# Expert weights fetched in long runs, with gate and up read at a stride of four

**Profile.** The page is one execution under the profiler, slowest core; times in us unless marked ns, Lnnn a source line. Parts: engine busy times, 40 slices in busy tenths (PEclk is TensorE's granted clock), DMA queues, the critical chain, the costliest instruction groups (busy, mean ns, idle before and its releaser), DMA issues.

```text
span 1032.9 us, 11549 instructions
## 1 busy us (share of the span) xinstructions
PE 930.9 (90%) x4335; PEld 499.6 (48%) x4335; DVE 469.3 (45%) x762; ACT 237.7 (23%) x362; POOL 124.7 (12%) x159
## 2 busy tenths in 40 slices
PE   1599999997989999699799999999999999999990
PEld 1267689886766665288433333333333333333330
DVE  2351355456798566712444433433433433443334
ACT  3342567535334443402300000000000000000000
POOL 1000122102243011800000000000000000000000
PEclk9699999999899999889899999999999999999996
DMA  9867663201222204234869999999999999999976
GB/s 341 287 214 244 236 223 123 82 1 34 76 92 87 82 1 162 93 152 163 325 246 372 396 393 396 395 394 396 393 397 393 395 396 393 396 395 398 395 288 252
DMA packets 116277, 271.01 MB, mean 262 GB/s; under 512 B 8564, under 2 KB 20868, under 8 KB 112660
## 3 DMA queue, kind: packets, MB, share of 16 engines
q1 hardware_dynamic: 109504, 264.26, 68.8%
q0 software_dynamic: 2944, 5.29, 1.4%
q10 hardware_dynamic: 3796, 1.02, 0.5%
HBM read 263.70 MB, written 11.03 MB: 266 GB/s over the span
## 4 chain that ended last, share of the span: by engine, by line
DMA 40%; PE 12%; SPq 4%; DVE 2%; issue 2%; ACT 1%; POOLq 0%; POOL 0%; DVEq 0%
DMA arena<-in_w_expert_up 38%; PE ps L633 5%; SPq L401 4%; PE ps L976 2%; PE ps L953 1%; DMA arena<-y_rows 1%; PE ps L994 1%; DVE arena L1620 1%; PE ps L785 0%; PE ps L818 0%; PE ps L810 0%; PE ps L892 0%; DMA y_rows<-hT,idx 0%; PE ps L880 0%; DVE xn L1579 0%
## 5 line engine op out<-in xcount | busy, mean ns | idle before, releaser
L976 PE MATMUL ps<-arena,hT 128*64 128x512 f32 x1024 | 225.8, 592 | 3.5 <-DMA arena<-in_w_expert_up 1.9
L976 PEld LDWEIGHTS ps<-arena,hT 128*64 128x64 f32 x1024 | 73.6, 137 | 149.8 <-issue 145.1
L953 PE MATMUL ps<-xn,hT 128*64 128x512 f32 x512 | 117.7, 602 | 0.9 <-DVE hT L1667 0.9
L994 PE MATMUL ps<-arena,hT 128*64 128x512 f32 x512 | 116.9, 598 | 0.6 <-issue 0.6
L633 PE MATMUL ps<-slot_r,xs_r 128*128 128x512 f32 x320 | 107.2, 407 | 2.5 <-issue 2.5
L633 PE MATMUL ps<-xs_r,slot_r 128*128 128x512 f32 x320 | 103.2, 404 | 4.0 <-DVE hT_r L1372 2.9
L1791 DVE TENSOR_SCALAR hT<-hT 128x256 f32<-128x256 f32 x32 | 9.4, 295 | 191.5 <-ACT hT L1278 191.5
L1278 ACT ACTIVATE hT<-ps 128x256 f32<-128x256 f32 x32 | 12.3, 384 | 359.4 <-PE ps L976 359.4
L633 PE MATMUL ps<-slot_r,hT_r 128*128 128x512 f32 x224 | 89.6, 400 | 0.0
L633 PEld LDWEIGHTS ps<-slot_r,xs_r 128*128 128x128 f32 x320 | 77.5, 261 | 13.4 <-issue 4.6
L953 PEld LDWEIGHTS ps<-xn,hT 128*64 128x64 f32 x512 | 37.1, 139 | 74.8 <-issue 73.7
(11 more groups left out here) (265 smaller groups left out, 1010.9 us busy)
## 6 DMA issues: line engine op xcount, KB each, us to landing
arena<-in_w_expert_gate SPq DMA_DIRECT2D x64, 1024.0 KB, 12.9
arena<-in_w_expert_up SPq DMA_DIRECT2D x64, 1024.0 KB, 14.7
arena<-in_w_expert_down SPq DMA_DIRECT2D x32, 2048.0 KB, 16.8
xn<-in_w_ada SPq DMA_DIRECT2D x16, 1024.0 KB, 5.0
arena<-in_w_in SPq DMA_DIRECT2D x12, 1024.0 KB, 7.8
arena<-in_w_ada SPq DMA_DIRECT2D x8, 1024.0 KB, 14.1
arena<-in_w_branch_gate SPq DMA_DIRECT2D x4, 2048.0 KB, 8.4
xs<-in_x SPq DMA_DIRECT2D x8, 512.0 KB, 7.8
```

What stands on the lines that cost most here:

```text
L953: mm = pe.matmul(ps[64 * h:64 * h + 64, 0, :], hot[:, hb, t, :], xn[:, t, h * CH:(h + 1) * CH], start=(t == 0), stop=(t == NT - 1), skip_g ...
L976: mm = pe.matmul(ps[64 * h:64 * h + 64, 2, :], xeT[:, k % 4, k // 4, :], w_gu(b)[:, :, k, 256 * h:256 * h + 256], start=(k == 0), stop=(k ...
L994: mm = pe.matmul(ps[64 * h:64 * h + 64, 4, :], hhT[:, f % 2, 64 * (f // 2):64 * (f // 2) + 64], w_dn(b)[:, f, h * CH:(h + 1) * CH], start= ...
```

**Starting point.**

- median of 3 runs: 1032.98 us (1031.26 to 1033.41)
- profiled execution, span: 1032.9 us
- TensorE busy: 930.9 us, 90% of the span
- VectorE busy: 469.3 us, 45%
- ScalarE busy: 237.7 us, 23%
- product with gate and up (line 976): 225.8 us busy
- gather (line 953): 117.7 us busy
- product with down (line 994): 116.9 us busy
- share of the chain that ended last put down to DMA: 40% of the span, 38% of it with the up weights

**Computes.**

```python
h2 = rms_norm(x, g_norm_ffn) * (1 + scale2) + shift2       # 512 x 1024; scale2, shift2 come from c @ w_ada
# router: top-1 of 4 groups, top-2 of the 8 experts in the group -> 2 experts and 2 weights per token
for e in range(32):                                         # on the tokens routed to e
    h = silu(xc @ w_gate[e]) * (xc @ w_up[e])               # w_gate, w_up: 1024 x 512
    y = h @ w_down[e]                                       # w_down: 512 x 1024
x = x + gate2 * (sum over the token's two experts of weight * y)
```

**Patch.** Partition p now holds a run of consecutive rows of each weight matrix: rows 8p to 8p + 7 of gate and up (fetched in two pieces of 8 KB), rows 4p to 4p + 3 of down (16 KB). The order of the input channels over chunks changes with it, so the normalised tokens, the router's weights and the scale and shift columns are laid out in that order too. The order of the hidden channels that the down product wants is now 4p + f, so the gate and up product reads its moving operand as every fourth column. The scale and shift columns of the second sub-layer go through a small tensor in DRAM instead of TensorE transposes.

```diff
+        def by_run(v):
+
+            return v.rearrange("(p k) -> p k", k=KC) if len(v.shape) == 1 else v.rearrange("(p k) n -> p k n", k=KC)
+
+        def by_chunk_of(v):
+
+            return v.rearrange("t (p k) -> t k p", k=KC)
...
             def load_gu_half(e, b, kh):
-                rows = slice(kh * D // 2, (kh + 1) * D // 2)
                 ks = slice(kh * KC // 2, (kh + 1) * KC // 2)
+                run = slice(kh * SLOT_W // 2, (kh + 1) * SLOT_W // 2)
                 for g, w in enumerate((w_expert_gate, w_expert_up)):
-                    src = w[0, bass.ds(e, 1), rows].rearrange("e (k p) n -> p (e k) n", p=P)
-                    sp.dma_start(w_gu(b)[:, g, ks], src).then_inc(gu_in[b][kh], 16)
+                    src = w[0, bass.ds(e, 1)].rearrange("e (p k) n -> p (e k n)", k=KC)[:, run]
+                    sp.dma_start(w_gu(b)[:, g, ks].rearrange("p k n -> p (k n)"), src).then_inc(gu_in[b][kh], 16)
...
             def load_dn(e, b):
-                src = w_expert_down[0, bass.ds(e, 1)].rearrange("e (k p) n -> p (e k) n", p=P)
-                sp.dma_start(w_dn(b), src).then_inc(dn_in[b], 16)
+                src = w_expert_down[0, bass.ds(e, 1)].rearrange("e (p k) n -> p (e k n)", k=FE // P)
+                sp.dma_start(w_dn(b).rearrange("p f n -> p (f n)"), src).then_inc(dn_in[b], 16)
...
+            def columns(r):
+
+                at = 64 * (1 - r)
+                pool.wait_ge(mod_rows, r + 2)
+                pool.dma_start(mod_2[r].rearrange("(j n) -> j n", j=2), modr[at:at + 64:32, :]).then_inc(mod_out, 16)
+                pool.wait_ge(mod_out, 16 * (r + 1))
+                pool.dma_start(cols[:, 3 - r, :], by_run(mod_2[r])).then_inc(cols_in, 16)
...
                     if u == KC:
-                        mod_columns(1)
+                        pe.wait_ge(mod_rows, 2)
...
-                if u == 2 * KC:
-                    mod_columns(2)
...
                 for k in range(KC):
                     mm = pe.transpose(ps[:, 2 * (t % 2) + k // 4, (k % 4) * P:(k % 4 + 1) * P],
-                                      xs[:, t, k * P:(k + 1) * P], ident[:])
+                                      by_chunk_of(xs[:, t, :])[:, k, :], ident[:])
...
+            def every_fourth(w, h):
+
+                return w.rearrange("p g (c k) -> p g k c", k=FE // P)[:, :, 2 * h:2 * h + 2, :]
+
             def gate_up(e, b, loads):
...
                     for h in range(2):
                         mm = pe.matmul(ps[64 * h:64 * h + 64, 2, :], xeT[:, k % 4, k // 4, :],
-                                       w_gu(b)[:, :, k, 256 * h:256 * h + 256], start=(k == 0),
+                                       every_fourth(w_gu(b)[:, :, k, :], h), start=(k == 0),
                                        stop=(k == KC - 1), skip_group_check=True)
...
             for t in range(NT):
-                act.activation(xn[:, t, :], xs[:, t, :], ACT.Copy, scale=st[:, 24 + t:25 + t]).then_inc(xn2_ok, 1)
+                act.activation(xn[:, t, :].rearrange("p (k c) -> p k c", k=KC), by_chunk_of(xs[:, t, :]), ACT.Copy,
+                               scale=st[:, 24 + t:25 + t]).then_inc(xn2_ok, 1)
```

More of the change, by code:

```diff
@@ L76, in hybrid_layer @@
         dil_rows = nc.dram_tensor("dil_rows", (SEQ, GW + 2 * NH), F32, kind="Internal").ap()
+        mod_2 = nc.dram_tensor("mod_2", (2, D), F32, kind="Internal").ap()
         y_rows = nc.dram_tensor("y_rows", (SEQ * 2 * 2, CH), F32, kind="Internal").ap()
@@ L113, in hybrid_layer @@
         ustage = small[:, 640:1168].rearrange("p (b n) -> p b n", b=2)
-        gn_rows = small[0:16, 640:768]
+        gn_rows = small[0:KC, 640:768]
         diff_i, diff_m = small[:, 912:1040].bitcast(I32), small[:, 1040:1168]
@@ L254, in hybrid_layer @@
         mod_cols = sem("mod_cols")
+        mod_out, cols_in = sem("mod_out"), sem("cols_in")
         gates_kept = sem("gates_kept")
@@ L487, in _ @@
             link(pool.affine_select(negstrict, negstrict, [[1, P]], ALU.is_gt, NEG, base=0, channel_multiplier=-1))
+            def columns(r):
[4 more added lines that the diff above has]
+                pool.dma_start(cols[:, 3 - r, :], by_run(mod_2[r])).then_inc(cols_in, 16)
             for u in range(QK_FIRST, QK_LAST + 1):
                 m, t, ch = u - QK_FIRST, u % NT, u // NT
+                if m == 0:
+                    columns(0)
+                if m == KC + 1:
+                    columns(1)
                 tt = t + (NT if ch != C_QK0 else 0)
@@ L591, in ada, with mod_columns @@
                 mm.then_inc(ada_used, 1)
[L593 to L597, removed]
+            def mod_columns():
+                pe.wait_ge(mod_rows, 1)
                 for q in range(4):
@@ L616, in _ @@
             pe.wait_ge(gains_in, 64)
-            pe.transpose(ps[:, 5, 0:16], gn_rows, ident[0:16, 0:16]).then_inc(gn_T, 1)
-            mod_columns(0)
+            pe.transpose(ps[:, 5, 0:KC], gn_rows, ident[0:KC, 0:KC]).then_inc(gn_T, 1)
+            mod_columns()
             def transposes_of(u):
@@ L676, in gate @@
                 if f == 0:
-                    pe.wait_ge(cols_ok, 3)
+                    pe.wait_ge(cols_ok, 1)
+                    pe.wait_ge(mod_rows, 3)
                 if f % NT == 0:
@@ L867, in _ @@
             pe.wait_ge(wr_in, 16 * 4)
-            pe.wait_ge(cols_ok, 3)
+            pe.wait_ge(cols_in, 32)
+            pe.wait_ge(cols_ok, 2)
             for k in range(KC):
@@ L1061, in _ @@
             seed(st[:, 20:24], st[:, 24:28], var_ok, 1, seed_ok)
-            for i, g in enumerate((g_norm_mix, g_norm_ffn)):
-                act.dma_start(gn_rows[8 * i:8 * i + 8, :], g[0].rearrange("(k p) -> k p", p=P)
-                              ).then_inc(gains_in, 16)
+            act.dma_start(gn_rows, g_norm_mix[0].rearrange("(k p) -> k p", p=P)).then_inc(gains_in, 16)
+            act.dma_start(gn[:, 1, :], by_run(g_norm_ffn[0])).then_inc(gains_in, 16)
             def load_bias(r):
@@ L1074, in _ @@
                 act.dma_start(gains[:, i, :], g[0:1, :].to_broadcast([P, HD])).then_inc(gains_in, 16)
-            act.dma_start(wr[:, :, 0:NG], w_router_group[0].rearrange("(k p) n -> p k n", p=P)).then_inc(wr_in, 16)
-            act.dma_start(wr[:, :, NG:], w_router_expert[0].rearrange("(k p) n -> p k n", p=P)).then_inc(wr_in, 16)
+            act.dma_start(wr[:, :, 0:NG], by_run(w_router_group[0])).then_inc(wr_in, 16)
+            act.dma_start(wr[:, :, NG:], by_run(w_router_expert[0])).then_inc(wr_in, 16)
             act.dma_start(br[:, 0:NG], b_router_group).then_inc(wr_in, 16)
@@ L1152, in _ @@
                 if u == KC + 1:
-                    act.wait_ge(mod_cols, 2)
+                    act.wait_ge(mod_out, 16)
                     act.wait_ge(gates_kept, 1)
@@ L1245, in _ @@
             act.wait_ge(g2_ps, 1)
+            act.wait_ge(mod_out, 32)
             act.activation(gate2h, ps[:, 6, :], ACT.Copy).then_inc(g2_ok, 1)
@@ L1354, in _ @@
             dve.wait_ge(gn_T, 1)
-            link(dve.tensor_copy(gn[:], ps[:, 5, 0:16].rearrange("p (g k) -> p g k", g=2)))
+            link(dve.tensor_copy(gn[:, 0, :], ps[:, 5, 0:KC]))
             dve.wait_ge(gains_in, 64)
@@ L1450, in _ @@
                     mod_round(1)
-                if u == KC + 1:
-                    dve.wait_ge(mod_cols, 2)
-                    dve.tensor_copy(two(cols[:, 3, :]), by_chunk[:, 2:4, :]).then_inc(cols_ok, 1)
                 if u == 2 * KC - 1:
                     mod_round(2)
[L1456 to L1459, removed]
+                if u == 2 * KC + 3:
+                    dve.wait_ge(cols_in, 32)
+                    dve.scalar_tensor_tensor(out=cols[:, 2, :], in0=cols[:, 2, :], scalar=1.0, in1=gn[:, 1, :],
+                                             op0=ALU.add, op1=ALU.mult).then_inc(cols_ok, 1)
             def softmax_max(s):
```

**Predicted.** It took TensorE to set the expert stage's period, with the DMA queues almost at their limit too. The stride's 220 us, less some 2 us of waits and transposes, gave 1250 us, range 1029 to 1290 us.

**Outcome.** New time over old: 1.232, so slower.

The changed kernel takes 1273.3 us (median of 4 runs, 1268.54 to 1275.14) against 1033.2 us before (1031.26 to 1035.45): 1.232 times as long, 95% interval 1.228 to 1.236. That is 240 us more.

A forecast was written before the change was run, and what follows sets the result against it.

The forecast's parts named there:

- main term: Gate and up product in the expert stage: the strided moving operand doubles its 6.87 us, adding 220 us over 32 experts.
- TensorE sets the period, with nothing to hide a longer product: Expert stage: TensorE repeats every 15.24 us, waiting for weights only 1.10 and 0.78 us, so added product time shows fully.
- TensorE's moving read suffers from the stride as its stationary read does: Gate and up product: its moving read slows like the 128-column weight load, 0.19 us consecutive against 0.31 us every fourth.
- The factor: Gate and up product takes 1.6 to 2.1 times 6.87 us; 2 times gives 220 us more, 1.6 times 132 us.
- A float32 stream is so slow that the read keeps up: Rival, gate and up product: at 0.43 us for 512 columns the stride costs nothing, weight waits go, time 1030 us.
- Longer runs give little: Expert-stage weight transfers: three full buffers hide nearly all the DMA limit, so faster transfers remove only 1.9 us of waits.
- The transposes taken out of the projections: Projections: two rounds of transposes leave TensorE, saving about 1 us.
- the rest of the new layout: Strided copies and transposes of the tokens, columns through DRAM: happens once, costs about as much as the removed transposes save.

**Why the prediction was right in its main term, and where a size was off.**

**The cause.** The kernel became 240 us slower because the gate and up product streams its moving operand with elements 16 bytes apart. TensorE makes 16 pairs of passes for it in each expert, one pass over 512 float32 columns in each column tile. A pair then takes 0.90 us instead of 0.43, the product 14.40 us instead of 6.87, and (14.40 - 6.87) x 32 experts = 241 us. With the stride put into the kernel before and nothing else changed, the time was 1269.44 us; with the whole change but for the stride it was 1028.76 us.

**TensorE sets the period, with nothing to hide a longer product: right.** The forecast read that TensorE repeats every 15.24 us and waits for weights for only 1.9 us in all, though the transfers ran at 395 GB/s and the chain that ended last named DMA. After, the period is 22.78 us; the 7.54 us more are the product's 7.53.

**TensorE's moving read suffers from the stride as its stationary read does: right.** The forecast took this from weight loads of the kernel before: 128 columns in 0.19 us with consecutive tokens, 0.31 us with every fourth. By column that is (0.31 - 0.19) / 128 = 0.94 ns more. In the changed product it is (0.90 - 0.43) / 512 = 0.92 ns more. With the moving operand read at other spacings and nothing else changed, a pair took 0.43 us at 4 bytes, 0.45 at 8, 0.90 at 16 and 0.92 at 32. The Trainium skill, "SBUF — State Buffer", section "Specifications (TRN2)", states lines of 16 bytes, of which a reader must hit each at least twice for full bandwidth. The runs agree on where the step lies. By that rule 8 bytes would give full bandwidth; measured, the pair took 5% longer there and the kernel 1044.74 us against 1028.76 us at 4 bytes (11 us of it in this product), and the measurement decides.

**The factor: this term of the sum was off.** The forecast charged 2.0 times 6.87 us, between bounds of 1.6 and 2.1, so 220 us; the product measured 2.10 times, so 241 us. That accounts for 21 of the 23 us between 1250 and 1273.3 us. The factor of 2 was a judgement: the rows gave 1.6 for a whole weight load and not the load's fixed part. They allowed a better number: the 0.94 ns a column of the weight load, times 512 columns, 16 pairs and 32 experts, would have been 246 us. Ratios of whole instructions carry their fixed parts; the difference divided by the elements does not. The stated range, 1029 to 1290 us, held both outcomes, the stride for nothing and the stride at double, so that the time lies in it says little.

**A float32 stream is so slow that the read keeps up: this did not happen.** It was the forecast's way to the other side, with a time of 1030 us. A tile's stream takes 0.43 / 512 = 0.84 ns an element, and one strided element takes 0.90 / 512 = 1.76 ns. It is no shared limit of the two tiles either: with one half strided and the other in unbroken runs, a strided pass took 0.90 us even while it ran alone, and the kernel 1273.7 us.

**Longer runs give little: right, and they do make transfers faster.** With no stride, the long runs raised the rate in the stage from 395 to 421 GB/s, and the waits at its end, 1.10 and 0.78 us, were gone. TensorE then sets the period of 15.24 us alone, so the kernel gained only 4.0 us (1028.76 against 1032.78 us; ratio 0.9961, interval 0.9943 to 0.998); 1.9 us of that are the waits, and where the rest lies is not resolved. The 421 GB/s are what TensorE draws in that period, 6.29 MB of weights and some 0.13 MB of results, and not a limit of the queues. In the changed kernel the faster transfers only wait longer for TensorE: the queue spent 389.5 us waiting for the gate and up product.

**The transposes taken out of the projections, about 1 us, and the rest of the new layout, about as much the other way: not resolved.** The gate and up product of the first expert starts at 517.16 us in the profiled run before and at 518.28 us in the one after, but at 511.50 us in the kernel with the long runs and no stride, whose code up to there is that of the changed kernel. The granted clock between 230 and 430 us was 0.96, 0.92 and 0.97 in these three, and a difference of 1 us is lost in that. Of the rest, the four strided copies of the tokens on ScalarE took 1.0 us more each.

**What to carry to other kernels.**

Before a layout moves a permutation into an operand, find how often that operand is read: here one permuted read sits in the product that sets the period, 16 pairs of passes an expert for 32 experts, and each element costs 0.92 ns more. Look in the trace for another read of the same engine at the same spacing, take its difference per element, and multiply it by the elements of the new read. Take it as an estimate: here it held between two reads, and one other weight load paid less than half as much (below). Float32 elements 8 bytes apart in the moving operand cost 5% here and 16 bytes apart a factor of 2.1, so a permutation that leaves them no more than 8 bytes apart is worth seeking. A DMA that fills the chain that ended last is not the only bound: with transfers 6.6% faster the kernel gained 0.4%.

**What the runs showed of the hardware.**

ScalarE pays about as much. The copy of the normalised tokens reads 1024 elements at a spacing of 32 bytes in the changed kernel; its line before and after (ns, minimum, median, maximum):

```profile
L1262 ACT ACTIVATE xn<-xs,st x4: 1132/1133/1149, 499.7 to 502.8; 128x1024 f32<-128x1024 f32 x4
```

```profile
L1286 ACT ACTIVATE xn<-xs,st x4: 2132/2136/2146, 503.2 to 509.3; 128x1024 f32<-128x1024 f32 x4
```

(2136 - 1133) / 1024 = 0.98 ns more for an element, close to TensorE's 0.92. The first line is of the kernel before, the second of the kernel after. It cost little, since it ran beside the routing on VectorE: the first gather waited 1.36 us for it, where it had waited 0.94 us for VectorE. Other spacings were not tried on ScalarE.

Not every read pays the same. The transposes of the tokens ahead of the router load 128 float32 columns of the tokens as weights, side by side in the kernel before and 32 bytes apart in the changed one (before, then after):

```profile
L880 PEld LDWEIGHTS ps<-ident,xs x32: 138/140/143, 472.4 to 495.0; 128*128 128x128 f32 x32
```

```profile
L900 PEld LDWEIGHTS ps<-ident,xs x32: 185/188/207, 475.8 to 498.5; 128*128 128x128 f32 x32
```

(188 - 140) / 128 = 0.38 ns more a column, where the weight load of the projections paid 0.94 ns at 16 bytes. The transposes themselves stayed at their pace (median 273 ns after 272). Why this load pays less stays open.

A fast column tile does not make up for a slow one. With one tile's operand strided and the other's in unbroken runs, the strided tile still had its 16 passes an expert at 0.905 us, which is 14.5 us, and the product took that. The unbroken tile made two passes beside every second strided pass and none beside the others. That fits issue in the order of the program, which has both passes of the strided half ahead of both of the other; another order was not tried.
